# VectorE makes two of the four weight sums, and A11 and A12 are split apart

## The diff under test

The rounding and the remainder of A11 and A12, one instruction of 1024 elements on ScalarE (hi_a) and one on VectorE (lo_a), become two of 512 each; those of A11 (hi_11, lo_11) stand at the head of the cycle before the pair, and those of A12 (hi_12, lo_12) later in it. S2 and S4 are made by VectorE, right after c11 and after u2 of the cycle before the pair; S1 and S3 stay with GpSimd, and in the first pair of each chunk all four do. The hunks left out only put the two new calls where the one old call was, ahead of the half-steps' first pairs.

```diff
@@ -392,8 +392,8 @@
         s_chunk = sem("chunk_used")
         s_pair = [sem(f"pair_loaded{n}") for n in range(2)]
         s_s1, s_s2, s_s4 = sem("sums_s1_s3_ready"), sem("sum_s2_ready"), sem("sum_s4_ready")
-        s_hia, s_his, s_hi22, s_hi34 = sem("a11_a12_hi"), sem("s2_s1_hi"), sem("a22_hi"), sem("s3_s4_hi")
-        s_loa, s_los, s_lo22, s_lo34 = sem("a11_a12_split"), sem("s2_s1_split"), sem("a22_split"), sem("s3_s4_split")
+        s_hi11, s_hi12, s_his, s_hi22, s_hi34 = sem("a11_hi"), sem("a12_hi"), sem("s2_s1_hi"), sem("a22_hi"), sem("s3_s4_hi")
+        s_lo11, s_lo12, s_los, s_lo22, s_lo34 = sem("a11_split"), sem("a12_split"), sem("s2_s1_split"), sem("a22_split"), sem("s3_s4_split")
         s_product = sem("products_done")
         s_a1, s_u2, s_u25, s_u3 = sem("p1_copied"), sem("sum_p1_p6"), sem("sum_p1_p6_p5"), sem("sum_p1_p6_p7")
         s_c11, s_c12, s_c22, s_c21 = sem("gate_second_half"), sem("gate_first_half"), sem("up_first_half"), sem("up_second_half")
...
@@ -624,6 +624,8 @@
                 nc.gpsimd.tensor_tensor(sums_raw[:, UNIT:3 * UNIT].rearrange("p (s c) -> p s c", s=2),
                                         w.rearrange("p (s c) -> p s c", s=2)[:, :, 0:UNIT],
                                         w[:, 2 * UNIT:4 * UNIT].rearrange("p (s c) -> p s c", s=2), ALU.add).then_inc(s_s1, 1)
+                if not chunk_of(pair)[1]:
+                    return
                 pool.wait_ge(s_s1, pair + 1)
                 nc.gpsimd.tensor_tensor(sums_raw[:, 3 * UNIT:4 * UNIT], sums_raw[:, 2 * UNIT:3 * UNIT], w[:, 0:UNIT],
                                         ALU.add).then_inc(s_s2, 1)
...
@@ -775,7 +777,7 @@
                 ext = TB - HALF
 
                 def p1(g):
-                    pe.wait_ge(s_loa, g + 1)
+                    pe.wait_ge(s_lo11, g + 1)
                     start = g == g0
                     c, first, _ = chunk_of(g)
                     if first:
...
@@ -792,6 +794,7 @@
                         pe.wait_ge(s_lo34, g + 1)
                         up_product(g, "P3", HALF, unit(5), first_half(h_hi, 1), first_half(h_lo, 1))
 
+                    pe.wait_ge(s_lo12, g + 1)
                     up_product(g, "P2", ext, unit(1), second_half(h_hi, 1), second_half(h_lo, 1),
                                (lambda i: pe.wait_ge(s_hlo, nn * KT + 2 * i + 2 + START)) if start else None)
                     if start:
...
@@ -1160,15 +1163,20 @@
                 act.wait_ge(s_modt, e + START)
                 nc.scalar.activation(mod_row[:], bank(6, 0, MOD_COLS), ACT.Copy).then_inc(s_modrow, 1)
 
-            def hi_a(g):
+            def hi_11(g):
                 act.wait_ge(s_pair[g % 2], (g // 2 + 1) * 16)
                 if fresh(g):
                     if g:
                         act.wait_ge(s_chunk, (g // PAIRS // 2 + 1) * MIX_CHUNKS - 1 + CREDIT)
                 else:
+                    act.wait_ge(s_product, DONE[g - 1, "P1"])
+                nc.scalar.activation(weights_hi[:, 0:UNIT], raws[g % 2][:, 0:UNIT], ACT.Copy).then_inc(s_hi11, 1)
+
+            def hi_12(g):
+                if not fresh(g):
                     act.wait_ge(s_product, DONE[g - 1, "P2"])
-                nc.scalar.activation(weights_hi[:, 0:2 * UNIT], raws[g % 2][:, 0:2 * UNIT],
-                                     ACT.Copy).then_inc(s_hia, 1)
+                nc.scalar.activation(weights_hi[:, UNIT:2 * UNIT], raws[g % 2][:, UNIT:2 * UNIT],
+                                     ACT.Copy).then_inc(s_hi12, 1)
 
             def hi_22(g):
                 if not fresh(g):
...
@@ -1314,13 +1322,13 @@
                 def cycle(g, c, n):
                     first, last = g == g0 + FIRSTS[step][c], g == g0 + FIRSTS[step][c + 1] - 1
                     following = g + 1 < FFNS * PAIRS and not fresh(g + 1)
+                    if following:
+                        hi_11(g + 1)
                     if not first:
                         hi_34(g)
-                        if g == g0 + 1:
-                            hi_a(g + 1)
                         silu_of(g - 1)
-                    if following and g != g0 + 1:
-                        hi_a(g + 1)
+                    if following:
+                        hi_12(g + 1)
                     if g == g0:
                         root_columns(nn)
                     if not first:
...
@@ -1794,9 +1804,24 @@
                     ins = stt(out=v, in0=y, scalar=gate[:, g, bass.ds(k + col, 1)], in1=v, op0=ALU.mult, op1=ALU.add)
                 ins.then_inc(s_xupd, 1)
 
-            def lo_a(g):
-                dve.wait_ge(s_hia, g + 1)
-                lo_of(weights_lo[:, 0:2 * UNIT], raws[g % 2][:, 0:2 * UNIT], weights_hi[:, 0:2 * UNIT]).then_inc(s_loa, 1)
+            def sum_s2(g):
+                dve.wait_ge(s_s1, g + 1)
+                tt(sums_raw[:, 3 * UNIT:4 * UNIT], sums_raw[:, 2 * UNIT:3 * UNIT], raws[g % 2][:, 0:UNIT],
+                   ALU.add).then_inc(s_s2, 1)
+
+            def sum_s4(g):
+                dve.wait_ge(s_s2, g + 1)
+                tt(sums_raw[:, 0:UNIT], sums_raw[:, 3 * UNIT:4 * UNIT], raws[g % 2][:, UNIT:2 * UNIT],
+                   ALU.add).then_inc(s_s4, 1)
+
+            def lo_11(g):
+                dve.wait_ge(s_hi11, g + 1)
+                lo_of(weights_lo[:, 0:UNIT], raws[g % 2][:, 0:UNIT], weights_hi[:, 0:UNIT]).then_inc(s_lo11, 1)
+
+            def lo_12(g):
+                dve.wait_ge(s_hi12, g + 1)
+                lo_of(weights_lo[:, UNIT:2 * UNIT], raws[g % 2][:, UNIT:2 * UNIT],
+                      weights_hi[:, UNIT:2 * UNIT]).then_inc(s_lo12, 1)
 
             def lo_22(g):
                 dve.wait_ge(s_hi22, g + 1)
...
@@ -1891,14 +1916,19 @@
                         if g - 1 != g0:
                             c12(g - 1)
                         gate_scaled(g - 1)
+                    if following:
+                        lo_11(g + 1)
+                    if not first:
                         lo_34(g)
-                        if g == g0 + 1:
-                            lo_a(g + 1)
                         gated(g - 1)
                     c11(g)
+                    if not last:
+                        sum_s2(g + 1)
                     u2(g)
-                    if following and g != g0 + 1:
-                        lo_a(g + 1)
+                    if not last:
+                        sum_s4(g + 1)
+                    if following:
+                        lo_12(g + 1)
                     u2_p5(g)
                     if g == g0:
                         c12(g)
```

More of the change, by code:

```diff
@@ L1504, in mixer_step @@
                     elif k == KT - 2:
-                        hi_a(g0)
+                        hi_11(g0)
+                        hi_12(g0)
                         hi_22(g0)
@@ L1617, in _ @@
                 square(0, k)
-            hi_a(0)
+            hi_11(0)
+            hi_12(0)
             hi_22(0)
@@ L2138, in mixer_step @@
                         if k == KT - 2:
-                            lo_a(g0)
+                            lo_11(g0)
+                            lo_12(g0)
                             lo_22(g0)
@@ L2192, in _ @@
                 add_square(0, k)
-            lo_a(0)
+            lo_11(0)
+            lo_12(0)
             lo_22(0)
```

## The computation

```python
def _swiglu(h, wg, wu, wd):
    return (jax.nn.silu(h @ wg) * (h @ wu)) @ wd

def _layer(x, mod, p, tables, ctx_ckv, ctx_krope):
    ...
    h = _rmsnorm(x, p["norm_ffn1"]) * (1 + sc1) + sh1
    x = x + 0.5 * g1 * _swiglu(h, p["w_ffn1_gate"], p["w_ffn1_up"], p["w_ffn1_down"])
    ...
    h = _rmsnorm(x, p["norm_ffn2"]) * (1 + sc3) + sh3
    x = x + 0.5 * g3 * _swiglu(h, p["w_ffn2_gate"], p["w_ffn2_up"], p["w_ffn2_down"])
```

## The kernel as it stood

| | before |
|---|---|
| median of 3 runs | 2778.35 us (2778.2 to 2783.52) |
| profiled execution | 2774.98 us, span 2773.2 us |
| TensorE matmul busy | 2699.1 us, 97% |
| VectorE busy | 2004.6 us, 72% |
| ScalarE busy | 1214.5 us, 44% |
| GpSimd busy | 645.8 us, 23% |
| VectorE, from one c11 to the next inside a chunk | 2458.75 to 2471.67 us |
| GpSimd sums S1 and S3, one instruction per pair | 88, mean 2744 ns |
| GpSimd sum S2 | 88, mean 1945 ns |
| GpSimd sum S4 | 88, mean 1707 ns |

### Profiler output for the unedited kernel

How to read it: one execution, slowest core, us unless ns; L and a number is a source line. 1 busy time by engine, 2 the same in 40 slices (tenths; PEclk the granted TensorE clock), 3 DMA queues, 4 the chain that set the end, 5 groups by cost and what they waited for, 6 DMA issues and landing times. The chain is left out here.

```text
span 2773.2 us, 44497 instructions
## 1 busy us (share of the span) xinstructions
PE 2699.1 (97%) x17878; PEld 2535.2 (91%) x17878; DVE 2004.6 (72%) x2648; ACT 1214.5 (44%) x1910; POOL 645.8 (23%) x323
## 2 busy tenths in 40 slices
PE   6999999999999999999999999999999999999997
PEld 3999999977799999999989999999778999999997
DVE  6878778766544788887988778787664358776866
ACT  5523434556522543343564335355563235443433
POOL 1322323012100123232322413210220003242240
PEclk9999999999999999999999999999999999999998
DMA  6444432210121243423334444322101222212312
GB/s 232 153 144 160 149 118 71 76 56 25 43 81 65 92 163 118 129 95 106 100 103 153 133 158 145 101 75 67 46 26 63 74 64 84 92 65 81 105 48 77
DMA packets 86444, 273.00 MB, mean 98 GB/s; under 512 B 8736, under 2 KB 10016, under 8 KB 86112
## 3 DMA queue, kind: packets, MB, share of 16 engines
q1 hardware_dynamic: 84800, 265.60, 28.7%
q10 hardware_dynamic: 1440, 4.56, 0.4%
HBM read 267.21 MB, written 2.92 MB: 97 GB/s over the span
## 5 line engine op out<-in xcount | busy, mean ns | idle before, releaser
L624 POOL TENSOR_TENSOR sums_raw<-raw_pairs 128x1024 f32<-128x1024 f32 x88 | 241.5, 2744 | 1616.0 <-DVE weights_lo L1679 1039.7
L652 PE MATMUL ps<-h_hi,weights_hi 128*128 128x322 f32 (+1 forms) x1408 | 446.2, 317 | 19.3 <-DVE h_lo L1679 8.7
L656 PE MATMUL ps<-h_hi,weights_lo 128*128 128x322 f32 (+1 forms) x1408 | 437.9, 311 | 0.0
L654 PE MATMUL ps<-h_lo,weights_hi 128*128 128x322 f32 (+1 forms) x1408 | 437.2, 311 | 0.0
L1679 DVE TENSOR_TENSOR weights_lo<-sums_raw,weights_hi 128x1024 fp32r<-128x1024 f32 (+2 forms) x296 | 329.4, 1113 | 57.9 <-ACT weights_hi L1212 26.6
L652 PE MATMUL ps<-t_hi,weights_hi 128*128 128x322 f32 (+1 forms) x1056 | 332.3, 315 | 0.5 <-DVE h_lo L1679 0.5
L656 PE MATMUL ps<-t_hi,weights_lo 128*128 128x322 f32 (+1 forms) x1056 | 328.0, 311 | 0.0
L654 PE MATMUL ps<-t_lo,weights_hi 128*128 128x322 f32 (+1 forms) x1056 | 327.2, 310 | 0.0
L652 PE MATMUL ps<-a_hi,weights_hi 128*128 128x320 f32 x1408 | 324.0, 311 | 0.9 <-DVE tmp L1852 0.9
L654 PE MATMUL ps<-a_lo,weights_hi 128*128 128x320 f32 x1408 | 320.9, 309 | 0.0
L656 PE MATMUL ps<-a_hi,weights_lo 128*128 128x320 f32 x1408 | 320.9, 309 | 0.0
(11 more groups left out here) (272 smaller groups left out, 5681.4 us busy)
## 6 DMA issues: line engine op xcount, KB each, us to landing
raw_pairs<-in_w_up SPq DMA_DIRECT2D x87, 1024.0 KB, 4.9
wm<-in_w_mod SPq DMA_DIRECT2D x88, 512.0 KB, 4.0
raw<-in_w_merge SPq DMA_DIRECT2D x32, 704.0 KB, 4.0
sums_raw<-in_w_down SPq DMA_DIRECT2D x56, 384.0 KB, 3.2
wm<-in_w_mod SPq DMA_DIRECT2D x80, 256.0 KB, 3.2
sums_raw<-in_w_down SPq DMA_DIRECT2D x64, 320.0 KB, 3.0
raw<-in_w_in SPq DMA_DIRECT2D x16, 512.0 KB, 3.7
raw<-in_w_out SPq DMA_DIRECT2D x16, 512.0 KB, 3.5
```

What stands on the lines that cost most here:

```text
L624: nc.gpsimd.tensor_tensor(sums_raw[:, UNIT:3 * UNIT].rearrange("p (s c) -> p s c", s=2), w.rearrange("p (s c) -> p s c", s=2)[:, :, 0:UNIT ...
L652: nc.tensor.matmul(out, whi, v, start=first, stop=False)
L654: nc.tensor.matmul(out, whi, v, start=False, stop=False)
L656: mm = nc.tensor.matmul(out, wlo, v, start=False, stop=last)
```

## A guess before measuring

The prediction took TensorE to bound the kernel, in the up phases together with VectorE's cycle. From 2778 us it took 22 for removed waits and added 15 for VectorE's longer cycle: 2771 us, range 2757 to 2788.

## On the chip

The kernel now needs 0.8% more time.

The changed kernel takes 2802.64 us (median of 4 runs, 2800.25 to 2803.59) against 2780.93 us for the kernel before on the same chip: 1.008 times as long, 95% interval 1.0065 to 1.0095. It is 0.8% slower, where 2771 us were forecast.

The account below looks back on a forecast made before the run.

Parts of the forecast that it names:

- some 15: Time lost again over eight chunks of each kind to VectorE's longer cycle: 11 to 20 us, some 15 in the total.
- TensorE's 56 waits for A11 and A12 together: Up phases, pairs neither first nor last: P1 waits for A11 and A12's remainder, 22.3 us in all; the change removes this.
- the 22.3 us that the sum credited: Up phases: all 56 waits of P1 for A11 and A12's remainder, counted as 22.3 us off the kernel's time.
- VectorE's two stretched operations: Beside S2 and S4: A11 and A12's remainder 2.39 to about 1.3 us, activations' 1.50 to about 0.8; 1.8 us less.
- stand at the second sum for 1.2 to 1.6 us: VectorE at S2, each pair neither first nor last: waits 1.2 to 1.6 us until GpSimd has S1.
- the cycle would be 13.3 to 13.5 us: VectorE's cycle per pair in the up phases: about 13.3 to 13.5 us, 0.8 to 1.0 us more than TensorE's.
- 2 us of slack: Start of a chunk: estimated 2 us before S3 and S4's remainder comes after P5's end; used up by pair four or five.
- the loss would be 1.1 to 1.7 us in a chunk of six and 0.3 to 0.75 us in one of five: TensorE's loss per chunk once the slack is used up; 11 to 20 us over eight chunks of each kind.
- The slower outcome that the prediction named: Chunks: slack nearer 1.3 us, lag 1.0 us per pair, 35 us lost, 2791 us; slower by over 0.2% had chance 0.28.
- the credit for the split: Up phases: splitting A11 and A12 ends P1's waits for their remainder, 22.3 us gained.

Follow-up runs that it names:

- the first four experiments: Against the changed kernel: S2 and S4 later, 2774.41 us; S2 from loaded weights, 2792.42; S3 and S4 split ahead of A11, 2829.6; S2 and S4 on GpSimd, 2765.9.

## Afterwards

### Why the prediction was wrong

**The main cause.** The changed kernel took 2802.6 us where 2771 were forecast. It is slower because of where VectorE meets the second sum: right behind c11 (the operation that finishes half of the gate tile from PSUM), in the 2.8 us in which GpSimd makes the first and third. With the same instructions, and the second and fourth sum only moved some operations down, the kernel took 2774.4 us instead of 2802.6, which is below the 2779.4 of the kernel before on the same chip. VectorE's cycle per pair fell from 13.62 to 13.05 us by that move. TensorE needs 12.47 us per pair (seven products of 1.78 us), so every 0.1 us of the cycle above that is lost once the slack of a chunk is used up. The times of the changed kernels go with the cycle:

| kernel | VectorE's cycle | median |
|---|---|---|
| S3 and S4 split ahead of A11 | 14.15 us | 2829.6 us |
| the change | 13.62 us | 2802.6 us |
| second sum without its wait | 13.45 us | 2792.4 us |
| u2 (the sum of P1 and P6, which reads PSUM) ahead of the second sum | 13.34 us | 2787.1 us |
| both sums later in the cycle | 13.05 us | 2774.4 us |
| A11 and A12 split, no sum moved | 12.73 us | 2765.9 us |
| both sums later, A12's remainder behind a PSUM operation | 12.65 us | 2766.5 us |
| before | 12.72 us | 2779.4 to 2780.9 us |

The kernel before stands outside the order: its TensorE waits for A11 and A12 together, with a cycle like that of the split kernel. The two quickest are not apart: 0.9957 (0.9942 to 0.9972) and 0.9949 (0.9932 to 0.9965) of the kernel before, each on its own chip. The kernels with u2 ahead and with A12's remainder moved ran on another chip than the first four experiments; the kernel before took 2780.6 us there and 2779.4 us here.

**What the wait is.** The semaphore isn't the cost by itself. With the second sum made of two loaded weights, which leaves the first sum out of it, so that it needed nothing from GpSimd, the kernel still took 2792.4 us: the sum began at once and lasted 2.27 us instead of 0.69, until 0.55 us after GpSimd's instruction. When GpSimd's instruction came ahead of VectorE's product of two SBUF operands, that lasted 3.03 us instead of 0.82. When VectorE's came first, as in the changed kernel, it kept its 0.82 us and GpSimd's took 2.81 us instead of the 2.38 us that it takes at its shortest. Operations that read one operand from PSUM kept their 0.45 to 0.50 us throughout; in the cycles read here they are also the only ones with a single SBUF operand, so which of the two properties frees them isn't shown. The Trainium skill, SBUF — State Buffer, section "SBUF: two separate sides", says that VectorE and GpSimd share a pair of ports as "an exclusive lock, not a bandwidth split", taken by a VectorE operation with two SBUF inputs or a GpSimd operation, whichever starts first, for the whole instruction. The traces agree at every row named here.

**The balance of the change.** Inside a chunk, against the kernel with only A11 and A12 split:
- Work: the two sums cost VectorE 1.2 us per cycle (0.6 each from start to start). With GpSimd they had held up two of VectorE's operations, the activations' remainder (1.51 instead of 0.82 us) and the remainder of S2 and S1 (1.40 instead of 1.22 us), together 0.87 us. Net 0.33 us. Measured, with the sums in a good place: 13.05 - 12.73 = 0.32 us.
- Place: 13.62 - 13.05 = 0.57 us more.
- In times: splitting A11 and A12 alone brought 2779.4 to 2765.9 us (13.5 us faster), the sums in the good place gave 8.5 us back, and their actual place another 28 us. Moving the sums to VectorE thus cost 37 us, where the forecast had some 15.

**Point by point.**
- That TensorE's 56 waits for A11 and A12 together would go: right in the main, seven waits are left. The split alone cut the idle time charged to the weights' remainders from 22.3 us to 5.6 us. But it brought only 13.5 us of time, not the 22.3 us that the sum credited. That figure is idle time of the weight load from 56 waits of unlike kinds. 49 of them last 0.23 to 0.51 us and come to 13.8 us, close to what the split brought. The other seven, 0.67 to 2.29 us, make up 8.5 us, and at one of their places, the first down tile at 1365 us, the kernel with the split waits too, 2.39 instead of 1.12 us. So the term that failed here is the 22.3 us, which took every wait of the weight load as time of the kernel.
- That VectorE's two stretched operations would shrink and that it would stand at the second sum for 1.2 to 1.6 us: right in kind, 1.66 us in the trace. But the stretch of A11 and A12's remainder was put down to the second and fourth sum. In the trace of before that operation started at 2472.48 us, inside GpSimd's first and third sum (2470.94 to 2473.80), which stays with GpSimd; the second sum came only behind it and was itself held up:

```profile
2473.87 2.14 POOL L628 TENSOR_TENSOR sums_raw<-sums_raw,raw_pairs 128x512 f32<-128x512 f32 x1
```

So the stretch of A12's remainder and the wait at the second sum are one and the same thing, GpSimd's first instruction shutting VectorE out. With the second sum out of the way A12's remainder was stretched to 1.87 us again. What went for good was the stretch of the activations' remainder (1.50 to 0.81 us) and 0.18 us of another.
- That the cycle would be 13.3 to 13.5 us, 0.8 to 1.0 us more than TensorE's: this step failed, and by its addition. The prediction's own terms, 12.9 for the old cycle, 1.8 less for the two stretches, 1.3 more for the two sums and 1.2 to 1.6 for the wait, add up to 13.6 to 14.0 us, and the trace has 13.62 us, a lag of 1.15 us per pair.
- That a chunk has 2 us of slack: also too much. After two cycles at 1.15 us of lag P7, the product that needs the remainder of the third and fourth sum, waited 0.84 us, so there were 2.30 - 0.84 = 1.46 us. This step failed too, an estimate for which the prediction named no row.
- That the loss would be 1.1 to 1.7 us in a chunk of six and 0.3 to 0.75 us in one of five: the consequence of both. With 1.15 us of lag and 1.46 us of slack the same sum gives 4 x 1.15 - 1.46 = 3.1 us and 3 x 1.15 - 1.46 = 2.0 us. In chunks without modulation work TensorE's gaps add up to 0.84 + 1.11 + 1.14 = 3.1 us and 0.81 + 1.12 = 1.9 us in the up phase. What wasn't in the sum at all: VectorE's lag runs on into the down tiles, which wait for c21 and for the activations' remainder, another 0.46 us in the chunk of six and 0.35 + 0.64 us in the chunk of five.
- The slower outcome that the prediction named, less slack and a lag of 1.0 us, 2791 us, was the right mechanism, and still 12 us short of what came. Of the 32 us between 2771 and 2802.6, 22 are the cost of the longer cycle (37 us where 15 were reckoned), and 9 the credit for the split (13.5 us where 22.3 were reckoned).
- Seven chunks, in whose cycles TensorE also computes modulation vectors and needs 13.6 us per pair, lost 0.9 us in all against the kernel before, their down tiles included, between the two traces. The nine other chunks lost 22 us, and the two mixers, which the change doesn't touch, 5 us at a granted clock that fell for some microseconds in them. The sum took no account of this difference between chunks.

### What to carry to other kernels

- When work is moved from GpSimd to VectorE, first look at what GpSimd keeps. While a GpSimd instruction on SBUF runs, put VectorE's operations that read PSUM and at most one SBUF operand beside it, and keep those with two SBUF operands, above all one that needs GpSimd's result, for after its end: the same instructions took 2802.6, 2787.1, 2774.4 and 2766.5 us in four orders.
- In a timeline, compare the end of a stretched VectorE operation with the end of GpSimd's. If one ends a fixed time after the other, the stretch is a stand-still, and taking a semaphore's wait away turns idle time into busy time: here 1.66 us of wait went and the cycle fell by 0.17 us.
- An engine whose busy share is 72% over the kernel can be the one that paces a stage. Add up its cycle there from start to start, and check that the sum of the terms is the number that is then used.

### What the runs showed of the hardware that was not expected

- Starting GpSimd's instruction earlier in the cycle, by splitting S3 and S4 ahead of A11, made the kernel 27 us slower (2802.6 to 2829.6 us), since it then came ahead of a VectorE operation of two SBUF operands instead of just behind its start. Who comes first decides who waits: 0.43 us for GpSimd in one order, 2.2 us for VectorE in the other.
- Two float32 inputs of 512 elements per partition are added in 0.69 us by VectorE and in 1.28 us at best by GpSimd (1.85 us in the mean of the 16 second sums that it still makes).
- The spans of the two profiles differ by 27.9 us, the medians by 21.7 us. The profile of before is of an execution of 2774.98 us, quicker than the median of 2780.93. Its granted clock also stayed at 2.4 GHz during the start, where that of after fell to 1.2 GHz. The windows of after, then the first and last of the same three of before (us, then busy us and count of TensorE, weight load, VectorE, ScalarE and GpSimd, granted clock, DMA share, GB/s):

```profile
30.00:40.00 10.00, 3.79 (x42) 0.98 (x42) 8.81 (x17) 8.21 (x18) 0.00 (x0) 0.83 0.88 340
40.00:50.00 10.00, 4.15 (x14) 3.78 (x15) 7.86 (x21) 6.90 (x16) 0.00 (x0) 0.50 0.34 139
50.00:60.00 10.00, 10.00 (x61) 10.00 (x60) 7.20 (x13) 4.48 (x8) 2.40 (x1) 0.82 0.00 0
```

```profile
30.00:40.00 10.00, 5.88 (x42) 1.10 (x34) 8.63 (x16) 8.24 (x18) 0.00 (x0) 1.00 0.86 318
50.00:60.00 10.00, 10.00 (x65) 10.00 (x65) 6.43 (x11) 4.40 (x7) 5.76 (x3) 1.00 0.01 2
```

In the window in which the clock fell TensorE was busy for 3.79 us, with 42 matmuls; in the kernel before for 5.88 us, with as many, and the clock stayed. By the first c11 the changed kernel was 2.1 us behind, but when TensorE began the second chunk only 0.25 us of it was left (177.53 against 177.28 us), so this dip doesn't explain the longer span. The conclusions rest on medians of several runs, and on the cycle read from the traces, which the clock's dips outside the chunks don't touch.
